# A six-slot ring in place of a four-slot ring for the expert weights of a fused two-block transformer kernel

**Profiler page.** The page is one execution under the profiler, slowest core; times in us unless marked ns, Lnnn a source line. Parts: engine busy times, 40 slices in busy tenths (PEclk is TensorE's granted clock), DMA queues, the critical chain, the costliest instruction groups (busy, mean ns, idle before and its releaser), DMA issues.

```text
span 2033.0 us, 24536 instructions
## 1 busy us (share of the span) xinstructions
PE 1932.1 (95%) x9797; PEld 1607.5 (79%) x9797; DVE 1516.2 (75%) x1663; ACT 1239.8 (61%) x1467; POOL 43.9 (2%) x62
## 2 busy tenths in 40 slices
PE   4889999999999999999899999999999999999998
PEld 4676899878788888787778788887788878888776
DVE  6774788656555554565589888998889889898885
ACT  3353456546644443555377777777777777777775
POOL 1000000000000000000310000000000000000100
PEclk9999999999999999999999999999999999999999
DMA  9664675575255555252299999999999999999993
GB/s 353 210 250 145 211 231 180 191 196 193 104 170 182 188 186 194 96 182 109 93 369 371 374 363 356 386 359 378 364 373 388 360 387 369 387 383 380 361 365 123
DMA packets 198714, 551.99 MB, mean 272 GB/s; under 512 B 8722, under 2 KB 44562, under 8 KB 198464
## 3 DMA queue, kind: packets, MB, share of 16 engines
q1 hardware_dynamic: 193568, 532.58, 72.0%
q0 software_dynamic: 4352, 16.52, 2.6%
q10 hardware_dynamic: 672, 1.25, 0.2%
HBM read 542.43 MB, written 12.08 MB: 273 GB/s over the span
## 4 chain that ended last, share of the span: by engine, by line
PE 57%; DVE 19%; DMA 14%; ACT 7%; issue 3%; SPq 0%; ACTq 0%; DVEq 0%
PE main L524 51%; DMA raw<-in_moe_w 12%; DVE wlo L1711 11%; ACT whi L1348 3%; PE Y L524 2%; PE X L524 2%; DMA raw<-in_w_in 1%; DVE work L1734 1%; PE Y L1051 1%; DMA raw<-in_ada_w 1%; ACT xn L1379 1%; DVE al L1702 1%; DVE gl L2170 1%; DMA raw<-in_w_out 0%; ACT gh L1609 0%
## 5 line engine op out<-in xcount | busy, mean ns | idle before, releaser
L1711 DVE TENSOR_TENSOR wlo<-raw,whi 128x1024 fp32r<-128x1024 f32 x946 | 1110.7, 1223 | 259.0 <-ACT whi L1348 255.3
L1348 ACT ACTIVATE whi<-raw 128x1024 fp32r<-128x1024 f32 x946 | 947.1, 1053 | 489.1 <-PE main L524 242.7
L524 PE MATMUL main<-whi,al 128*128 128x512 f32 x1504 | 595.7, 396 | 33.4 <-DVE wlo L1711 22.4
L524 PE MATMUL main<-whi,ah 128*128 128x512 f32 x1504 | 588.0, 391 | 0.0
L524 PE MATMUL main<-wlo,ah 128*128 128x512 f32 x1504 | 587.5, 391 | 0.0
L524 PEld LDWEIGHTS main<-whi,al 128*128 128x128 f32 x1504 | 283.5, 188 | 107.8 <-issue 26.8
L524 PEld LDWEIGHTS main<-whi,ah 128*128 128x128 f32 x1504 | 283.3, 188 | 60.1
L524 PEld LDWEIGHTS main<-wlo,ah 128*128 128x128 f32 x1504 | 283.7, 189 | 56.0
L524 PE MATMUL main<-whi,gl 128*128 128x512 f32 x560 | 219.5, 392 | 0.0
L524 PE MATMUL main<-whi,gh 128*128 128x512 f32 x560 | 218.2, 390 | 0.0
L524 PE MATMUL main<-wlo,gh 128*128 128x512 f32 x560 | 218.0, 389 | 0.0
(11 more groups left out here) (272 smaller groups left out, 1349.1 us busy)
## 6 DMA issues: line engine op xcount, KB each, us to landing
raw<-in_moe_w SPq DMA_DIRECT2D x338, 1024.0 KB, 7.3
raw<-in_dense_w SPq DMA_DIRECT2D x42, 1024.0 KB, 5.1
raw<-in_w_in SPq DMA_DIRECT2D x40, 1024.0 KB, 5.4
raw<-in_ada_w SPq DMA_DIRECT2D x24, 1024.0 KB, 7.3
raw<-in_w_up SPq DMA_DIRECT2D x22, 1024.0 KB, 5.2
raw<-in_w_down SPq DMA_DIRECT2D x11, 1024.0 KB, 4.9
raw<-in_w_o SPq DMA_DIRECT2D x8, 1024.0 KB, 5.2
raw<-in_ple_gate_w SPq DMA_DIRECT2D x8, 1024.0 KB, 5.2
```

Of the source, the lines that this page charges most:

```text
L524: ins = nc.tensor.matmul(out, lhsT, rhs, start=start, stop=stop)
L1348: fn(whi[:, s, half], raw[:, r, half], ACT.Copy).then_inc(sem, 1)
L1711: last = V.tensor_tensor(wlo[:, s, half], raw[:, r, half], whi[:, s, half].bitcast(F32), ALU.subtract)
```

**Starting point.**

| | before |
|---|---|
| median of the runs | 2033.37 us |
| profiled execution, its own time | 2036.06 us |
| its span, first to last instruction | 2033.0 us |
| PE busy in the span | 1932.1 us (95%) |
| VectorE busy | 1516.2 us (75%) |
| ScalarE busy | 1239.8 us (61%) |
| expert stage, first to last matmul, about | 1009 to 1990 us |
| share of the chain of waits on the expert units' loads | 12% |

**Task.**

```python
def moe_swiglu(x, router_w, w1, w3, w2):
    logits = (xt @ router_w).astype(jnp.float32)
    top_vals, top_idx = lax.top_k(logits, TOP_K)
    gates = jax.nn.softmax(top_vals, axis=-1)
    ...
    for e in range(N_EXPERTS):
        out = out + combine[:, e:e + 1] * swiglu(xt, w1[e], w3[e], w2[e])
```

**Modification.** The expert units get a ring of their own, with ERAW = 6 slots and a semaphore for each (`e_raw`). Four of the slots are those of `raw`; the fifth and sixth, `more_raw`, lie in the arena `work` behind the buffers of the expert stage, in a part that is free once the second layer's row norm has been taken (`xn_ready` of norm 6). The positions 0 to 3 go to the slots of `raw` at the same waits as before. The positions 4 and 5 wait for that norm. From position 6 on, a load waits for the remainder of the position six before it, not four. ScalarE waits on the new semaphores, and ScalarE and VectorE read a unit from `expert_slot(pos)`. Nothing is computed otherwise, `whi` and `wlo` keep three slots, and all other weights, the gate behind the stage among them, keep the ring of four.

```diff
+ERAW = 6
...
+        more_raw = wk(LATE + 512 + (KD + 8) * P, ERAW - RAW, UNIT)
...
+        e_raw = [sem(f"e_raw_{i}") for i in range(ERAW)]
...
+        def expert_slot(pos):
+
+            j = pos % ERAW
+            return raw[:, (NU + j) % RAW, :] if j < RAW else more_raw[:, j - RAW, :]
...
-            for s in range(2):
-                n = NU + s
-                sp.wait_ge(lo_ready, split_no[units[n - RAW]] + 1)
-                sp.dma_start(slot(n, 2, D), expert_unit(0, s)).then_inc(raw_loaded[n % RAW], 16)
+            def load_unit(pos, src):
+
+                to = expert_slot(pos)[:, 0:src.shape[1] * src.shape[2]].rearrange("p (k n) -> p k n", k=src.shape[1])
+                sp.dma_start(to, src).then_inc(e_raw[pos % ERAW], 16)
+
+            for pos in range(2):
+                sp.wait_ge(lo_ready, NS - RAW + pos + 1)
+                load_unit(pos, expert_unit(0, pos))
...
-                    n = NU + pos
-                    sp.wait_ge(lo_ready, it * (2 * UE) + (NS + pos - RAW + 1 + (EXPERTS * UE if over else 0)))
+                    if not over and it == 0 and pos < RAW:
+                        sp.wait_ge(lo_ready, NS - RAW + pos + 1)
+                    elif not over and it == 0 and pos < ERAW:
+                        sp.wait_ge(*xn_ready.after(6, TT - 1))
+                    else:
+                        sp.wait_ge(lo_ready, it * (2 * UE) + (NS + pos - ERAW + 1 + (EXPERTS * UE if over else 0)))
                     if over:
                         sp.sem_inc(unit_turn, 1)
-                    src = expert_unit(e, pos % UE)
-                    sp.dma_start(slot(n, src.shape[1], src.shape[2]), src).then_inc(raw_loaded[n % RAW], 16)
+                    load_unit(pos, expert_unit(e, pos % UE))
...
-                act.wait_ge(raw_loaded[n % RAW], it * (16 * 2 * UE // RAW) + 16 * (n // RAW + 1))
+                s = NS + pos
+                act.wait_ge(e_raw[pos % ERAW], it * (16 * 2 * UE // ERAW) + 16 * (pos // ERAW + 1))
                 act.wait_ge(unit_used, it * (2 * UE) + (s - HALF + 1))
-                round_unit(s % HALF, n % RAW, hi_ready)
+                round_unit(s % HALF, expert_slot(pos), hi_ready)
```

More of the change, by code:

```diff
@@ L461, in fused_blocks @@
         NU, NS = len(units), len(split_no)
-        assert 2 * UE % RAW == 0 and 2 * UE % HALF == 0 and all(u in split_no for u in units[-RAW:])
+        assert UE % ERAW == 0 and 2 * UE % HALF == 0 and all(u in split_no for u in units[-RAW:])
         def kn(w, kh, n):
@@ L1343, in _, with round_unit @@
             split = [0]
-            def round_unit(s, r, sem):
+            def round_unit(s, src, sem):
                 for half in (slice(0, UNIT // 2), slice(UNIT // 2, UNIT)):
-                    fn(whi[:, s, half], raw[:, r, half], ACT.Copy).then_inc(sem, 1)
+                    fn(whi[:, s, half], src[:, half], ACT.Copy).then_inc(sem, 1)
             def split_to(n):
@@ L1356, in split_to @@
                         act.wait_ge(unit_used, s - HALF + 1)
-                    round_unit(s % HALF, at % RAW, hi_ready)
+                    round_unit(s % HALF, raw[:, at % RAW, :], hi_ready)
                 split[0] = max(split[0], n)
@@ L1570, in _ @@
             for pos in range(2):
[L1571 to L1572 removed]
+                s = NS + pos
+                act.wait_ge(e_raw[pos % ERAW], 16 * (pos // ERAW + 1))
                 act.wait_ge(unit_used, s - HALF + 1)
[L1574 removed]
+                round_unit(s % HALF, expert_slot(pos), hi_ready)
             act.wait_ge(margin_ready, 1)
@@ L1578, in expert_split @@
             def expert_split(it, pos):
-                n, s = NU + pos, NS + pos
-                act.wait_ge(raw_loaded[n % RAW], it * (16 * 2 * UE // RAW) + 16 * (n // RAW + 1))
+                s = NS + pos
+                act.wait_ge(e_raw[pos % ERAW], it * (16 * 2 * UE // ERAW) + 16 * (pos // ERAW + 1))
                 act.wait_ge(unit_used, it * (2 * UE) + (s - HALF + 1))
-                round_unit(s % HALF, n % RAW, hi_ready)
+                round_unit(s % HALF, expert_slot(pos), hi_ready)
             def gathered_hi(i):
@@ L1655, in tail_split @@
                     act.wait_ge(tail_used, t - HALF + 1)
-                round_unit(t % HALF, t % RAW, tail_hi)
+                round_unit(t % HALF, raw[:, t % RAW, :], tail_hi)
             rms_std(7)
@@ L1705, in norm_out, with rest_of_unit @@
                         read_out(last, key)
-            def rest_of_unit(s, r, hi, before, done):
+            def rest_of_unit(s, src, hi, before, done):
                 for n, half in enumerate((slice(0, UNIT // 2), slice(UNIT // 2, UNIT))):
                     dve.wait_ge(hi, before + (n + 1))
-                    last = V.tensor_tensor(wlo[:, s, half], raw[:, r, half], whi[:, s, half].bitcast(F32), ALU.subtract)
+                    last = V.tensor_tensor(wlo[:, s, half], src[:, half], whi[:, s, half].bitcast(F32), ALU.subtract)
                 last.then_inc(done, 1)
@@ L1748, in split_to @@
                     gemv_to(sum(1 for x in ada_at if x < at))
-                    rest_of_unit(s % HALF, at % RAW, hi_ready, 2 * s, lo_ready)
+                    rest_of_unit(s % HALF, raw[:, at % RAW, :], hi_ready, 2 * s, lo_ready)
                 split[0] = max(split[0], n)
@@ L2057, in expert_split_first @@
                 s = NS + pos
-                rest_of_unit(s % HALF, (NU + pos) % RAW, hi_ready, 2 * s, lo_ready)
+                rest_of_unit(s % HALF, expert_slot(pos), hi_ready, 2 * s, lo_ready)
             LG, LG2, EQ, ONE1, ONE2, SH, CHO, T = (choice[:, k] for k in range(8))
@@ L2140, in expert_split @@
                 s = NS + pos
-                rest_of_unit(s % HALF, (NU + pos) % RAW, hi_ready, it * (4 * UE) + 2 * s, lo_ready)
+                rest_of_unit(s % HALF, expert_slot(pos), hi_ready, it * (4 * UE) + 2 * s, lo_ready)
             dve.wait_ge(e_filled[X], 1)
@@ L2244, in tail_split @@
             def tail_split(t):
-                rest_of_unit(t % HALF, t % RAW, tail_hi, 2 * t, tail_lo)
+                rest_of_unit(t % HALF, raw[:, t % RAW, :], tail_hi, 2 * t, tail_lo)
             normalise(7)
```

**Estimate beforehand.** TensorE was taken to bound the expert stage at 118.47 us per expert, with waits from late loads on top. Savings of 15.4 + 6.5 + 3.0 = 24.9 us from 2033.37 gave 2008.5 us, range 2004 to 2021.

**After the run.** New time over old: 0.9887, so faster.

The changed kernel takes 2008.45 us in the median of four runs (2007.11 to 2010.56), against 2033.03 us for the kernel before, now with a fourth run of it (2029.02 to 2033.52). The ratio is 0.9887 with a 95% interval of 0.9875 to 0.9900. On another occasion the two were timed again: 2007.5 against 2031.25 us, ratio 0.9886 (0.9868 to 0.9904). The profiled execution took 2007.11 us, its span 2005.3 us, 27.7 less than the span of before.

A forecast was written before the change was run, and what follows sets the result against it.

The forecast's parts named there:

- the three terms: Expert stage: savings of 15.4 us in experts 1 to 6, 6.5 in expert 0 and 3.0 in expert 7.
- The same triggers fetch the unit two places further on: SP's loads from position 6: old trigger list kept, each unit landing two units earlier against its use, 5.6 us.
- Experts 1 to 6: Steps between stores of results: 726.26 us less six times 118.47 saves 15.4 us; visible waits give 8.8 as lower end.
- Expert 0: First matmul to first store, 128.2 us: TensorE's waits for late loads go, 6.5 us saved, between 4.5 and 8.5.
- the head start: Positions 4 and 5 load after the norm, while the router runs: 2 MB, about 5 us of transfers, at no cost.
- Expert 7: Last expert: waits for late loads go, those behind VectorE's first additions stay; 3.0 us saved, between 2.1 and 4.5.
- What is late next: After the change: VectorE in the last expert, whose additions no ring can hide, and TensorE itself; no size given.
- The transfers bind: Rival, expert stage: DMA engines are full, so only two units loaded early count, 5.8 us, giving 2027.5 us; chance 0.07.
- Half the waits come back elsewhere: Rival: three slots of `whi` and `wlo` and fixed engine order cause lateness instead; 12.5 us saved, 2020.9 us; chance 0.11.
- A lower rate with more in flight: Rival, SP's DMA queue: up to six loads in flight run slower, 3.0 us per unit, 27 us more, 2060; chance 0.03.
- Nothing happens: Rival: SP is held up elsewhere, as by the wait for token rows, so the ring doesn't fill: 2033 us; chance 0.04.

The follow-up runs named there:

- the depth undone: Changed kernel with six slots and early loads of positions 4 and 5 kept, but later loads waiting for the remainder four places before: 2032.35 us, ratio 0.9996.
- the run with ten more transfers: Changed kernel with ten added 512 KB transfers per expert from SBUF to a scratch array in HBM, on SP's queue: 2042.24 us, ratio 1.0057.
- The two transfers of 512 KB: Kernel before, with POOL's store of results and SP's load of token rows cut to 16 of 128 rows: 2026.68 us, ratio 0.9969.

**Why the prediction was right, and where it was not.**

The forecast was 2008.5 us; 2008.45 was measured. The medians agree more closely than the working deserves, and that part is luck. Between the two recorded executions the three terms measure 16.0 + 6.5 + 5.9 = 28.4 us where 24.9 were forecast; a start of the stage 0.5 us later and an end 0.2 us longer, which no edit touches, leave the 27.7 us between the spans. The terms were read from one execution, 2.7 us above its median, and the loss differs between executions (7.8 us in six steps with the depth undone, 16.0 before), while the medians of the kernel before lay between 2031 and 2035 us on the several occasions. By steps:

- **The same triggers fetch the unit two places further on.** Right, and shown: with the trigger put back the gain was gone, at all else equal.
- **Experts 1 to 6: 15.4 us taken, 8.8 the lower end.** 726.26 became 710.22, 16.0 less. The pace of an expert without waits, read as 118.47 from one expert of before, is 118.37. Taking the steps between stores, and not the visible waits, was right: nearly half of the loss doesn't show in the rows of waits. Of these 7.2 us, 1.7 are a slow start behind the wait of the earlier trace rows, as the prediction had it in words: after TensorE had stood for some 2 us, ten matmuls took 3.99 us from start to start (1150.77 to 1154.76), not the 2.27 that 227 ns each would be, and the granted clock was 0.50, the lower of its two levels (1.2 GHz):

```profile
1152.00:1154.00 2.00, 2.00 (x6) 1.58 (x5) 1.50 (x3) 2.00 (x4) 0.00 (x0) 0.50 0.87 309
```

  It is the only such stretch of the stage in this trace; behind the 2.55 us of the earlier trace rows there is none. Twelve visible waits, each shown some 0.16 us too short (390 less 227 ns), would be another 2.0 us by estimate. The rest isn't told apart.
- **Expert 0: 6.5 taken.** From the first matmul, at 1009.72 now, to the store 121.70 us, where it was 128.20: 6.5 less. That it agrees to the tenth is luck: 6.5 was taken near the middle of 4.5 to 8.5, for late loads alone, and 1.4 of the measured 6.5 us are the head start, as the run without it shows.
- **Expert 7: 3.0 taken, 2.1 to 4.5 the ends. This term was mis-sized.** From the seventh store to ScalarE's last two copies of a result it is 1841.64 to 1961.88, 120.2 us. In the trace of before those copies stand at

```profile
1989.76 0.97 ACT work L1631 x2
```

  so it was 126.1, and the term measures 5.9 us, beyond its upper end. It was put together from visible waits: the waits for a remainder fell by 2.9 (4.4 to 1.5), that of the turn by 1.3 (3.3 to 2.0), 4.2 us in all. The remaining 1.7 us don't show as waits of TensorE. For the other experts the working had used the distance of two events for just that reason; for this one it didn't.
- **The head start: no cost, and counted for nothing in the sum.** No cost is right, and without it the median is the same; nothing was a little low, as expert 0 gains 1.4 us by it in the traces.
- **What is late next.** Named as VectorE's additions in expert 7 and TensorE itself; the chain of expert 7 shows the first, and spreading them gave 3.7 us in the medians.
- **The rivals.** The transfers bind: refuted from both sides, 2007.66 without the head start and 2007.21 with 2.1 MB more per expert. The Trainium skill, "DMA: Bandwidth & Descriptors", section "Where 436 GB/s comes from", would have the HBM side bind at about 358 GB/s; 382, 401 and 413 GB/s were held over whole experts here, so the measurement decides against it for this core. The Trainium skill, "HBM Reference", section "Specifications (TRN2)", says that a core streaming alone measures about 425 GB/s; the 413 GB/s of the run with ten more transfers, a mix of loads and stores, agrees with that, a little below it. Half the waits come back elsewhere: no, the six experts have no row of TensorE left, with the same three slots of `whi` and `wlo`. A lower rate with more in flight: no, the six experts moved 381 to 382 GB/s each where it was 365 to 383, and at 413 GB/s loads took 13.4 us to land in the median, which is some five at 2.5 us each under way (an estimate). Nothing happens: no, the loads left the chain.
- **What the prediction left open:** why some loads take 9 us and more with four slots. The two transfers of 512 KB, tried afterwards, account for at most 10 of some 24 us; the rest stays open.

**What to carry to other kernels.**

When a stage is bound by one engine and a stream feeds it at some 90% of what the stream can carry (382 of 413 GB/s here), the depth of the ring is read from the spread of the landing times, not from their median: here 7.3 us in the median fitted into four slots and up to 12.9 did not, and one slot more covered nearly all of it. The pace without waits is the distance between two equal events in the best repetition, and the sum of what the other repetitions take above it is the price of the waits; waits of a pipelined engine are shown too short, and that holds for the last repetition too. A busy share of the transfer engines near one is no sign that they are full; more traffic put on the queue shows it.

**What the runs showed of the hardware that was not expected.**

The prediction read from two windows that a full busy share is not a full queue; the runs show how little the share says. The busy share of the DMA engines was 0.99 at 365 GB/s, 1.00 at 382, 1.02 at 401 and 1.03 at 413, and still 0.65 at 194 with the loads cut in half, so it hardly tells a queue with room from one without.

The kernel with four slots is not only slower but scatters more: 2023.7 to 2037.5 us in fifteen runs on one occasion, where the ring of six at its full depth, with and without the head start, stayed within 2006.1 to 2011.1 in all its thirteen runs. Four slots with short loads stayed within 2006.34 to 2010.19. So it is the lateness of the loads that differs from execution to execution.
